# Four of the sample's expert gathers issued ahead of eight of the prompt's

## The chip, the cores and the metric

The kernel runs on the 8 cores of one Trainium2 chip. Every core runs the same program on its own share of the tokens, and no core waits for another. The metric is the device time in microseconds (us) of the slowest core.

## The reference

One encoder layer is applied to a prompt of 256 tokens and to a sample of 1024 tokens, with shared weights and width 1024. A norm and one input projection feed neighbourhood attention and a two-way state-space mixer; their outputs go through an output projection and are added to the input. Then comes the part that the change touches, a retrieval of experts:

```python
qry = (xb @ w_query).reshape(t, PEER_HEADS, 2, PEER_D_KEY)
s = jnp.einsum('thzk,hznk->thzn', qry, sub_keys)
sv, si = lax.top_k(s, PEER_TOPK)
...
u = expert_u[idx]
v = expert_v[idx]
act = gelu(jnp.einsum('td,thkd->thk', xb, u)) * gate
return jnp.einsum('thk,thkd->td', act, v)
```

For each token and each of 8 heads, 16 of 16384 experts are chosen by two-stage top-k. Each expert has an up-row u and a down-row v of 1024 float32. The dot product of the token with u, through gelu and times a softmax gate, weighs v in the sum. A last norm ends the layer.

## The kernel before, in words

Each core owns 32 tokens of the prompt and 128 of the sample. Its first half projects, mixes and attends for both. The order of the work on every engine is written out by hand, one call after another; each engine runs its list in order, and semaphores tie the lists together. A small table (T_TABLE) gives the order in which results pass through four PSUM banks called tr.

*Experts of the prompt.* The 32 tokens times 8 heads times 16 experts are laid out as 32 gathers (p = 0 to 31) of 128 rows. A gather of up-rows (`up_rows`, line 691, tile urows, four buffers) and one of down-rows (`down_rows`, line 701, tile vrows, eight buffers) move 0.5 MB each, 4 KB a row. GpSimd issues both. VectorE makes one dot product for each gather of up-rows (`prompt_dot`, line 2428). After 16 of them ScalarE does the gelu (line 1788), and VectorE builds the weights (`prompt_weights`, lines 2435 and 2437). TensorE then sums the down-rows in eight stages of four gathers (`spread_prompt`, line 1225), and VectorE adds each stage's two halves (`prompt_add`, line 2448). The gathers 24 to 27 of the down-rows use the buffers of stage 4 and wait until it is done, 28 to 31 those of stage 5. Stages 4 to 7 need the weights of the second 16 experts.

*Experts of the sample.* The 128 tokens fill the partitions. For each head (n = 2 to 9) and each expert j = 0 to 15, one gather (`both_rows`, line 713, tile rows, a ring of eight buffers) brings the up-row and the down-row of the chosen expert together, 8 KB a row, 1 MB a gather, 128 gathers in all. VectorE makes the dot product (`dot`, line 2462) in groups of mostly four, for head 2 in groups of 1, 1, 2, 4, 4, 4. ScalarE makes gelu (line 1817), weight (line 1820) and a diagonal matrix (line 1826), and TensorE multiplies the down-rows by it into a sum in PSUM (`spread_pick`, line 1287). This frees the ring's buffer, and the gather eight places later waits for it. The first four gathers wait only for the indices. The next four also wait for stage 7 of the prompt, as their buffers lie where vrows lies.

*Indices.* They come from VectorE: `first_half(n)` gives those of j = 0 to 7 (its last instruction is line 2371), `second_half(n)` those of j = 8 to 15. The scores that they need come from TensorE (query product line 1266, score line 1277, weights wq loaded by the sync engine's queue) and ScalarE (lines 1798, 1804). Around the border VectorE's list reads:

```python
first_half(NP)
prompt_dot(30)
prompt_dot(31)
prompt_weights(1)
...
prompt_add(7, 1)
second_half(NP)
gates(NP)
```

*The border on GpSimd.* Its list ends with a hand-written mix of `up_rows` and `down_rows`, the last calls being `up_rows(31)`, `down_rows(23)`, then `down_rows(24)` to `down_rows(31)`, and then a loop over all heads n and all j of `both_rows(n, j)`. RING is 8 and NP is 2. Gathers of GpSimd go through one DMA queue (q0), the loads of the sync engine through another (q1); both run on the core's 16 DMA engines.

Of the kernel before, what the change touches and what calls it, by code (L numbers as in the profile page):

```python
# [25 lines left out]
TOPK = 16  # L26
# [77 lines left out]
NP = 2  # L104
# [94 lines left out]
def t_last(names):  # L199
# [3 lines left out]


AT = {
    "consts": 104896, "ones": 186464, "ncol": 142944, "taps": 151360, "cbias": 160544, "xraw": 204320, "sq": 151520,
    "sq_sum": 173664, "h0_hi": 45664, "h0_lo": 59104, "h1_hi": 26752, "h1_lo": 108000, "h2_hi": 87936, "h2_lo": 122784,
    "rstd": 137568, "wraw": 221152, "w_hi": 178112, "w_lo": 143168, "xp1": 84832, "xcb1": 186976, "xp2": 64096,
    "xcb2": 151520, "bown": 165344, "cT": 158912, "zT": 21536, "qT": 167104, "kO": 43584, "kN": 97856, "kP0": 17024,
    "kP1": 17024, "vst1": 21536, "vst2": 122784, "vO": 102720, "vN": 173888, "vp0": 201856, "vp1": 151520, "dtT1": 16608,  # L210
    "dtT2": 17024, "dt": 177568, "adt": 16608, "dbias": 203904, "alog": 171392, "btw": 217312, "dt_raw": 170976,
    "dt_u": 157696, "dt_t": 158112, "dt_t2": 155232, "dt_s": 21120, "dt_prod": 217536, "adt_btw": 17024, "far": 160608,
    "wst": 160256, "dirw": 16512, "grow": 104768, "ms": 45664, "mp": 21536, "drow": 43584, "nrow": 219104, "btok1": 17024,
    "btok2": 45664, "xw1": 102720, "xw2": 211936, "state1": 80736, "state2": 124640, "gate_s": 24704, "gate_p": 201856,
    "sums_s": 41536, "sums_p": 155648, "xtok_s": 175520, "xtok_p": 161248, "yn_s": 227296, "yn_p": 17024, "m_s": 72544,
    "m_p": 163296, "seg_s": 195712, "seg_p": 23584, "cb_s": 21536, "cb_p": 23584, "tmp_s": 45664, "tmp_p": 17024,
    "junk2_s": 24704, "junk2_p": 17024, "ssq2_s": 50272, "ssq2_p": 24608, "bias0": 64096, "bias1": 66912, "bias2": 69216,
    "bias3": 28800, "bias4": 31104, "bias5": 33408, "bias6": 35712, "bias7": 68192, "biasP": 84832, "logits": 45664,
    "probs": 151360, "probsT": 220128, "logitsP": 19072, "probsP": 161248, "probsTP": 199808, "top": 107968,
    "total": 87904, "inv": 186304, "mixS": 50272, "mixP": 175520, "part_p": 169792, "stream0": 71520, "stream1": 186336,  # L220
    "wo0": 24704, "wo1": 112096, "wo2": 182208, "wo3": 143168, "wo4": 131808, "wo5": 163008, "wo6": 87936, "wo7": 93760,
    "ffn_p": 163008, "ffn_s": 147264, "wrow": 32896, "xo_p": 60000, "xo_s": 178112, "hf_p": 169792, "hf_s": 49280,
    "hT_s": 182240, "hT_p": 210912, "junk": 116192, "junk_p": 173888, "wq0": 155968, "wq1": 54368, "wq2": 36992,
    "wq3": 41088, "wq4": 32896, "wq5": 225248, "wq6": 28800, "wq7": 64096, "wq8": 45184, "wq9": 24704, "wq10": 93760,
    "wq11": 112096, "wq12": 221152, "wq13": 131808, "wq14": 87904, "wq15": 135904, "keysT": 16512, "iota": 142944,
    "pick_of": 177984, "urows": 71520, "vrows": 186336, "acc_p": 108000, "qyS": 97856, "qyP": 206816, "sc_s": 129760,
    "rest": 128736, "sv": 102048, "si": 102176, "sif": 102304, "cand": 162112, "crest": 161888, "cidx": 101824,
    "cjunk": 92032, "cv": 102432, "ci": 161024, "cif": 102496, "idxf": 160960, "idx": 53376, "ex": 102560, "neg": 102624,
    "den": 160928, "pgate": 162336, "dots": 161248, "a": 58464, "diag": 36992, "diag_p": 124640, "ssq": 28800,
    "ssq_ffn": 162976, "idxh": 161088, "idx_p": 101568, "wo_p": 186336, "h_own": 190336, "qpart": 202720, "fold": 142976,  # L230
    "r_tok": 186368, "r_diag": 171808, "by_token": 160576, "by_query": 161216, "rows0": 68192, "rows1": 76384,
    "rows2": 143168, "rows3": 151360, "rows4": 186336, "rows5": 194528, "rows6": 202720, "rows7": 210912,
}


def encoder_layer(nc, xT, x_own, norm_col, w_in, bias_s, bias_p, conv_w, conv_b, dt_bias, a_log, d_row, ssd_norm,
# [15 lines left out]
    RING, GROUP = 8, 4  # L252
# [3 lines left out]
    with ExitStack() as ctx:  # L256
# [5 lines left out]
        ones = sb("ones", [P, P])  # L262
        ncol, taps, cbias = sb("ncol", [P, KD]), sb("taps", [P, CORES * CONV_TAPS]), sb("cbias", [P, CORES])
        xraw, sq, sq_sum = sb("xraw", [P, KD, PART]), sb("sq", [P, 2, PART]), sb("sq_sum", [P, PART])
        h_ = [[sb(f"h{s_}_{part}", [P, KD, SEG_N[s_]], F32R) for part in ("hi", "lo")] for s_ in range(3)]
        r_tok, r_diag = sb("r_tok", [P, 3, TILES[1]]), sb("r_diag", [P, PART])
        by_token, by_query = sb("by_token", [P, 4 + WINDOW - 1]), sb("by_query", [P, 2])
        h_own, rstd = sb("h_own", [P, KD, OWN_W]), sb("rstd", [P, COLS])
        wraw = sb("wraw", [P, RAW, D])
# [3 lines left out]
        bown, cT, zT, qT = sb("bown", [P, 2, OWN_W]), sb("cT", [P, 2, OWN_W]), sb("zT", [P, 4, OWN_W]), sb("qT", [P, 4, OWN_W])  # L273
        kO, kN, kP = sb("kO", [P, 4, OWN_KEYS]), sb("kN", [P, 2, PART]), [sb(f"kP{i}", [P, 2, KEYS_P]) for i in range(2)]
        vst1, vst2 = sb("vst1", [P, 2, KEYS_P + CH_S]), sb("vst2", [P, PART])
        vO, vN, v_p = sb("vO", [P, 4, P]), sb("vN", [P, 2, 4, P]), [sb(f"vp{i}", [P, 2, 2 * P]) for i in range(2)]
        dtT = [None, sb("dtT1", [P, NEAR]), sb("dtT2", [P, 2 * PART])]
        dt, adt = sb("dt", [P, SETS, HEADS]), sb("adt", [P, SETS, HEADS])
        dbias, alog, btw = sb("dbias", [P, SETS, HEADS]), sb("alog", [P, SETS, HEADS]), sb("btw", [P, OTHERS_S, OTHERS_S])
        raw, u, t, t2, s = (sb(f"dt_{n}", [P, SETS, HEADS]) for n in ("raw", "u", "t", "t2", "s"))  # L280
        prod = sb("dt_prod", [P, OTHERS_S, HEADS, OTHERS_S])
        adt_btw, far = sb("adt_btw", [P, OTHERS_S, HEADS]), sb("far", [P, OTHERS, HEADS])
        wst, dirw, grow = sb("wst", [P, OTHERS, HEADS]), sb("dirw", [P, 2, OTHERS]), sb("grow", [P, 4, HEADS])
        ms, mp = sb("ms", [P, OTHERS_S, P]), sb("mp", [P, 2, 2, P])
        drow, nrow = sb("drow", [P, SSD_W]), sb("nrow", [P, SSD_W])
# [9 lines left out]
        bias, biasP = [sb(f"bias{i}", [P, KEYS_S]) for i in range(HEADS)], sb("biasP", [P, 2, KEYS_P])  # L295
        logits, probs, probsT = sb("logits", [P, 2, KEYS_S]), sb("probs", [P, 2, KEYS_S]), sb("probsT", [P, 2, WINDOW * P])
        logitsP, probsP, probsTP = (sb(n, [P, 2, KEYS_P]) for n in ("logitsP", "probsP", "probsTP"))
        top, total, inv = sb("top", [P, 2]), sb("total", [P, 2]), sb("inv", [P, 2])
        mixS, mixP, part_p = sb("mixS", [P, KD, P]), sb("mixP", [P, KD, CH_P]), sb("part_p", [P, D])
        wo_p, stream, wo, wrow = sb("wo_p", [P, KD, D]), [sb(f"stream{i}", [P, STREAM, D]) for i in range(SRING // STREAM)], [sb(f"wo{k}", [P, D]) for k in range(KD)], sb("wrow", [P, D])  # L300
# [353 lines left out]
        def _(pool):  # L654
# [40 lines left out]
            def down_rows(p):  # L695
                n, j = divmod(p, TOPK)
                pool.wait_ge(t_done, t_last([("st", 2, i) for i in range(4)]))
                pool.wait_ge(idx_ready, 2 * n + j // (TOPK // 2) + 1)
                if p >= VR:
                    pool.wait_ge(t_done, T_AT[("ps", (p - VR) // VSTAGE, 1)] + 1)  # L700
                pool.indirect_dma_start(out=vrows[:, p % VR], out_offset=None, in_=halves,  # L701
                                        in_offset=bass.IndirectOffsetOnAxis(ap=idx_p[:, 1, n, j:j + 1], axis=0),
                                        bounds_check=2 * N_EXP - 1, oob_is_err=True).then_inc(v_in[p % VR], 16)

            def both_rows(n, j):
                p = pick(n, j)
                if j % (TOPK // 2) == 0:
                    pool.wait_ge(idx_ready, 2 * n + j // (TOPK // 2) + 1)
                if p >= RING:
                    pool.wait_ge(spread, p - RING + 1)  # L710
                elif p >= RING // 2:
                    pool.wait_ge(t_done, t_last([("ps", STAGES - 1, half) for half in range(2)]))
                pool.indirect_dma_start(out=rows[p % RING][:], out_offset=None, in_=experts,  # L713
                                        in_offset=bass.IndirectOffsetOnAxis(ap=idx[:, n, j:j + 1], axis=0),
                                        bounds_check=N_EXP - 1, oob_is_err=True).then_inc(row_in[p % RING], 16)
# [98 lines left out]
            up_rows(30)  # L814
            up_rows(31)
            down_rows(23)
            down_rows(24)
            down_rows(25)
            down_rows(26)
# [3 lines left out]
            down_rows(30)  # L823
            down_rows(31)
            for n in range(NP, NU):
                for j in range(TOPK):
                    both_rows(n, j)

        @block.tensor
# [2073 lines left out]
```

## Time and profile before

| | us |
|---|---|
| median of 3 runs | 865.07 |
| lowest and highest run | 856.59, 907.21 |
| the profiled execution, its own time | 859.1 |
| its span on the slowest core (core 4) | 857.3 |
| spans of its 8 cores | 831.6 to 857.3 |

The profile is one execution. A span runs from the first to the last instruction of a core; the execution's own time has 1.8 us more. PE is TensorE, PEld its weight loads, DVE VectorE, ACT ScalarE, POOL GpSimd. A timeline row gives the start, the duration, the engine, the line, the operation, out<-in, shapes and count, and in brackets how long the engine was idle ahead of it and what ended that. Rows on POOL show the time of issuing a gather, not its transfer. In a stretch view the number beside each engine is its busy time in the stretch; PEclk is the clock granted to TensorE as a share of full speed, the DMA share is the mean busy share of the 16 DMA engines, and the last column is GB/s.

### The profile page before, as it was taken

The numbers are of one execution on the slowest core, as the hardware profiler recorded it, in microseconds if no ns is written. First come the engines' busy times: TensorE is split into PE (matmuls) and PEld (weight loads), VectorE is DVE, ScalarE is ACT, GpSimd is POOL, SyncE is SP. The second block draws the span as 40 slices with busy tenths as digits, with TensorE's granted clock in tenths as the row PEclk, the third lists the DMA queues.
The fourth block names the chain that finished last, engine by engine and source line by source line (L and its number), as shares of the span: only waits on it lengthen the run. The fifth ranks groups of instructions, "written<-read, shape, count | busy, mean of one in ns | idle before, by whom it ended". The sixth has DMA issues, their size and how long they took to land.

```text
span 857.3 us, 9395 instructions; the slowest of 8 cores (831.6 to 857.3 us)
## 1 busy us (share of the span) xinstructions
PE 666.3 (78%) x2870; PEld 428.4 (50%) x2870; DVE 500.3 (58%) x1460; ACT 297.8 (35%) x697; POOL 266.9 (31%) x230
## 2 busy tenths in 40 slices
PE   2998899999999968992367849767678677667684
PEld 2987788898679844560033424323243333323231
DVE  2788853475669885544177445574745647365433
ACT  4758844236434232521032222323231321313223
POOL 2142420000014646330523234332343333343340
PEclk9999999999999988885667788988898888889798
DMA  7454624636898999997899899999999999999993
GB/s 216 106 151 141 180 75 129 195 134 188 268 295 248 303 304 324 321 325 249 266 329 316 277 281 328 334 321 318 338 334 328 336 314 321 338 312 333 325 333 141
DMA packets 48161, 228.82 MB, mean 267 GB/s; under 512 B 6352, under 2 KB 9680, under 8 KB 31600
## 3 DMA queue, kind: packets, MB, share of 16 engines
q0 software_dynamic: 27648, 167.78, 60.1%
q1 hardware_dynamic: 20464, 60.45, 22.8%
q8 instruction: 23, 0.38, 0.2%
q14 instruction: 26, 0.21, 0.1%
HBM read 227.56 MB, written 0.66 MB: 266 GB/s over the span
## 4 chain that ended last, share of the span: by engine, by line
PE 40%; DMA 26%; issue 13%; DVE 8%; POOL 5%; ACT 5%; another core or an unknown queue 0%; SPq 0%; POOLq 0%; DVEq 0%; ACTq 0%
DMA rows<-in_experts,idx 18%; PE acc L844 17%; PE tr L1287 10%; DMA urows<-in_experts,idx_p 7%; POOL rows L713 4%; DVE junk L2462 3%; PE acc L849 2%; PE tr L1013 1%; ACT a L1820 1%; DMA xraw<-in_xT 1%; PE sc L844 1%; ACT diag L1826 1%; PE acc L1266 1%; DVE h_lo L2106 1%; PE tr L1193 1%
## 5 line engine op out<-in xcount | busy, mean ns | idle before, releaser
L1287 PE MATMUL tr<-rows,diag 128*128 128x512 f32 x512 | 271.9, 691 | 111.9 <-ACT diag L1826 111.8
L2462 DVE SCALAR_TENSOR_TENSOR junk<-rows,hf_s 128x1024 f32<-128x1024 f32 x128 | 155.2, 1225 | 164.4 <-DMA rows<-in_experts,idx 164.0
L1287 PEld LDWEIGHTS tr<-rows,diag 128*128 128x128 f32 x512 | 110.3, 222 | 261.9 <-issue 132.5
L713 POOL DMA_INDIRECT rows<-in_experts,idx x128 | 151.3, 1182 | 263.9 <-PE tr L1287 204.8
L844 PE MATMUL acc<-h_hi,w_hi 128*128 128x462 f32 (+1 forms) x272 | 105.0, 386 | 17.9 <-DVE h_lo L2106 16.6
L844 PE MATMUL acc<-h_lo,w_hi 128*128 128x462 f32 (+1 forms) x272 | 100.6, 370 | 0.0
L844 PE MATMUL acc<-h_hi,w_lo 128*128 128x462 f32 (+1 forms) x256 | 94.7, 370 | 0.0
L691 POOL DMA_INDIRECT urows<-in_experts,idx_p x32 | 39.6, 1236 | 139.8 <-DVE idx_p L2369 95.5
L844 PEld LDWEIGHTS acc<-h_hi,w_hi 128*128 128x128 f32 x272 | 52.3, 192 | 29.2 <-DVE h_lo L2106 17.0
L1817 ACT ACTIVATE a<-dots 128x4 f32<-128x4 f32 (+2 forms) x38 | 7.7, 203 | 134.5 <-DVEq L2465 134.5
L844 PEld LDWEIGHTS acc<-h_lo,w_hi 128*128 128x128 f32 x272 | 52.5, 193 | 3.7
L1798 ACT ACTIVATE qyS<-acc 128x128 f32<-128x128 f32 x16 | 4.4, 278 | 141.7 <-PE acc L1266 97.7
L2428 DVE SCALAR_TENSOR_TENSOR urows<-urows,hf_p 128x1024 f32<-128x1024 f32 x32 | 39.2, 1224 | 20.9 <-DMA urows<-in_experts,idx_p 19.6
L844 PEld LDWEIGHTS acc<-h_hi,w_lo 128*128 128x128 f32 x256 | 49.1, 192 | 4.0
L1225 PE MATMUL tr<-vrows,diag_p 128*32 128x512 f32 x128 | 24.5, 912 | 34.1 <-issue 18.7
L701 POOL DMA_INDIRECT vrows<-in_experts,idx_p x32 | 34.5, 1079 | 48.8 <-PE tr L1225 38.1
L2172 DVE SCALAR_TENSOR_TENSOR xcb<-xp,taps,xcb 128x420 f32<-128x420 f32 (+1 forms) x48 | 44.6, 929 | 7.6 <-ACT xcb L1607 6.3
L2099 DVE TENSOR_TENSOR w_lo<-wraw,w_hi 128x1024 fp32r<-128x1024 f32 x28 | 35.2, 1256 | 21.4 <-ACT w_hi L1531 21.2
L1531 ACT ACTIVATE w_hi<-wraw 128x1024 fp32r<-128x1024 f32 x30 | 31.6, 1056 | 37.5 <-PE acc L844 26.0
L1826 ACT ACTIVATE diag<-consts,a 128x128 f32<-128x128 f32 x128 | 41.6, 391 | 1.2
L1266 PEld LDWEIGHTS acc<-hT_s,wq 128*128 128x128 f32 x256 | 33.1, 205 | 7.7 <-issue 7.7
L1266 PE MATMUL acc<-hT_s,wq 128*128 128x128 f32 x256 | 33.4, 289 | 0.0
(323 smaller groups left out, 879.9 us busy)
## 6 DMA issues: line engine op xcount, KB each, us to landing
wraw<-in_w_in SPq DMA_DIRECT2D x40, 512.0 KB
stream<-in_w_query SPq DMA_DIRECT2D x16, 512.0 KB, 6.1
wq<-in_w_query SPq DMA_DIRECT2D x16, 512.0 KB, 18.3
wo_p<-in_w_out SPq DMA_DIRECT2D x8, 512.0 KB, 10.3
wo<-in_w_out SPq DMA_DIRECT2D x8, 512.0 KB, 8.0
xraw<-in_xT SPq DMA_DIRECT2D x8, 462.0 KB, 6.2
bias<-in_bias_s SPq DMA_DIRECT2D x8, 288.0 KB, 10.1
rows<-in_experts,idx POOLq DMA_INDIRECT x128, 10.2
```

Source lines behind the costliest of these rows:

```text
L691: pool.indirect_dma_start(out=urows[:, p % UR], out_offset=None, in_=halves, in_offset=bass.IndirectOffsetOnAxis(ap=idx_p[:, 0, n, j:j + 1 ...
L701: pool.indirect_dma_start(out=vrows[:, p % VR], out_offset=None, in_=halves, in_offset=bass.IndirectOffsetOnAxis(ap=idx_p[:, 1, n, j:j + 1 ...
L713: pool.indirect_dma_start(out=rows[p % RING][:], out_offset=None, in_=experts, in_offset=bass.IndirectOffsetOnAxis(ap=idx[:, n, j:j + 1], ...
L844: mm = pe.matmul(bank_of(g)[:, 0:width(g)], w[wi][:, slot(u_), k * P:(k + 1) * P], moving(g, hj, k), start=(k + i == 0), stop=(k == KD - 1 ...
L1266: mm = pe.matmul(q_ps[:, b % 2, 0:CH_S], wq[b][:, k * P:(k + 1) * P], hT_s[:, k], start=(k == 0), stop=(k == KD - 1))
L1287: mm = pe.matmul(st_y[:, h * 512:(h + 1) * 512], diag[:, p % RING], rows[p % RING][:, D + h * 512:D + (h + 1) * 512], start=(p == 0), stop ...
L1531: act.activation(w[0][:, n % WR], wraw[:, u_ % RAW], ACT.Copy).then_inc(w_hi, 1)
L1826: act.activation(diag[:, p % RING], idm, ACT.Copy, scale=a[:, n, j:j + 1]).then_inc(diag_ready, 1)
L2099: dve.tensor_tensor(w[1][:, n % WR], wraw[:, u_ % RAW], w[0][:, n % WR].bitcast(F32), ALU.subtract).then_inc(w_lo, 1)
L2172: ins = dve.scalar_tensor_tensor(out, src[:, j:j + width], tap, out, ALU.mult, ALU.add)
L2428: dve.scalar_tensor_tensor(urows[:, p % UR], urows[:, p % UR], 1.0, hf["p"][:], ALU.mult, ALU.mult, accum_out=dots[:, n, j:j + 1]).then_in ...
L2462: own.add(dve.scalar_tensor_tensor(junk[:, p % 2], rows[p % RING][:, 0:D], 1.0, hf["s"][:], ALU.mult, ALU.mult, accum_out=dots[:, n, j:j + ...
```

## The change

Four calls are put between `down_rows(23)` and `down_rows(24)` in GpSimd's list, and the loop at its end leaves these four out. What each call waits for is unchanged. The table of fixed addresses in the on-chip memory (AT, which gives every tile its place) is replaced by another one in which tiles lie at other places; sizes and the waits in the code are the same.

```diff
@@ AT: every address differs, three lines of it @@
-    "r_tok": 186368, "r_diag": 171808, "by_token": 160576, "by_query": 161216, "rows0": 68192, "rows1": 76384,
-    "rows2": 143168, "rows3": 151360, "rows4": 186336, "rows5": 194528, "rows6": 202720, "rows7": 210912,
...
+    "rows0": 22880, "rows1": 215904, "rows2": 80544, "rows3": 114944, "rows4": 47456, "rows5": 31072, "rows6": 55648,
+    "rows7": 39264,
...
@@ block.gpsimd @@
             up_rows(30)
             up_rows(31)
             down_rows(23)
+            both_rows(NP, 0)
+            both_rows(NP, 1)
+            both_rows(NP, 2)
+            both_rows(NP, 3)
             down_rows(24)
             down_rows(25)
             down_rows(26)
...
             down_rows(30)
             down_rows(31)
             for n in range(NP, NU):
-                for j in range(TOPK):
+                for j in range(RING // 2 if n == NP else 0, TOPK):
                     both_rows(n, j)
```

## Rows read from the trace of the kernel before

**Rows 1.** The cores of the profiled execution: span of each, mean granted clock.
```profile
...
core 4: 857.3 us, clock 0.885
core 5: 855.9 us, clock 0.877
...
core 7: 855.0 us, clock 0.888
...
```

**Rows 2.** Stretch view, core 4, the long stream; columns in its first line.
```profile
core 4: us, PE busy (x) PEld busy (x) DVE busy (x) ACT busy (x) POOL busy (x), PEclk, DMA share, GB/s
500.00:840.00 340.00, 245.54 (x614) 114.04 (x612) 184.27 (x653) 88.63 (x285) 124.61 (x104) 0.87 0.98 326
```

**Rows 3.** Waits of core 4 from 500 to 857 us, longest first.
```profile
...
POOL rows L713 <- PE tr L1287: 164.7, 33, 12.8
DVE junk L2462 <- DMA rows<-in_experts,idx: 147.1, 80, 6.5
...
```

**Rows 4.** Timeline, GpSimd, core 4: start, duration, instruction, idle before it.
```profile
...
407.60 1.00 POOL L701 DMA_INDIRECT vrows<-in_experts,idx_p  x1 [32.49 <-PE tr L1225]
...
416.76 1.01 POOL L701 DMA_INDIRECT vrows<-in_experts,idx_p  x1 [0.30 <-issue]
418.07 1.01 POOL L713 DMA_INDIRECT rows<-in_experts,idx  x1 [0.30 <-issue]
...
430.98 1.01 POOL L713 DMA_INDIRECT rows<-in_experts,idx  x1 [7.96 <-PE tr L1225]
...
447.54 1.01 POOL L713 DMA_INDIRECT rows<-in_experts,idx  x1 [11.58 <-PE tr L1287]
...
```

**Rows 5.** Timeline, VectorE, core 4.
```profile
...
391.81 0.17 DVE L2371 CAST idx<-idxf 128x8 uint32<-128x8 f32 x1
...
400.43 1.23 DVE L2428 SCALAR_TENSOR_TENSOR urows<-urows,hf_p 128x1024 f32<-128x1024 f32 x1 [1.83 <-DMA urows<-in_experts,idx_p]
...
440.56 1.22 DVE L2462 SCALAR_TENSOR_TENSOR junk<-rows,hf_s 128x1024 f32<-128x1024 f32 x1
...
465.35 1.23 DVE L2462 SCALAR_TENSOR_TENSOR junk<-rows,hf_s 128x1024 f32<-128x1024 f32 x1 [1.41 <-DMA rows<-in_experts,idx]
...
```

**Rows 6.** Timeline, TensorE, core 4.
```profile
...
403.05 5.84 PE L1225 MATMUL tr<-vrows,diag_p 128*32 128x512 f32 x32 [15.97 <-issue]
419.60 3.64 PE L1225 MATMUL tr<-vrows,diag_p 128*32 128x512 f32 x16 [10.71 <-DMA vrows<-in_experts,idx_p]
426.81 3.36 PE L1225 MATMUL tr<-vrows,diag_p 128*32 128x512 f32 x16 [3.56 <-DMA vrows<-in_experts,idx_p]
...
```

**Rows 7.** Stretch view, core 4, the gap and the rows after it.
```profile
...
395.00:415.00 20.00, 5.84 (x32) 1.47 (x32) 6.09 (x10) 0.21 (x1) 5.88 (x6) 0.61 0.55 181
430.00:450.00 20.00, 12.89 (x50) 8.26 (x47) 14.87 (x86) 7.17 (x18) 5.08 (x5) 0.64 0.98 329
...
```

**Rows 8.** DMA queues from 392 to 402 us: packets, MB, share of 16 engines.
```profile
...
q1 hardware_dynamic: 707, 2.56, 70.1%
q0 software_dynamic: 128, 0.45, 14.8%
...
```

**Rows 9.** DMA queues from 410 to 420 us.
```profile
...
q0 software_dynamic: 742, 2.73, 94.1%
...
```

**Rows 10.** DMA queues from 430 to 450 us.
```profile
...
q0 software_dynamic: 907, 6.56, 98.3%
...
```

**Rows 11.** Stretch view of the gap on cores 5 and 7.
```profile
...
core 5: us, PE busy (x) PEld busy (x) DVE busy (x) ACT busy (x) POOL busy (x), PEclk, DMA share, GB/s
395.00:415.00 20.00, 6.41 (x32) 1.57 (x32) 6.08 (x10) 0.21 (x1) 6.01 (x6) 0.55 0.61 202
...
core 7: us, PE busy (x) PEld busy (x) DVE busy (x) ACT busy (x) POOL busy (x), PEclk, DMA share, GB/s
395.00:415.00 20.00, 6.50 (x32) 1.57 (x32) 10.10 (x47) 1.31 (x2) 3.89 (x4) 0.66 0.65 224
...
```

**Rows 12.** The dot products of the sample's rows (line 2462).
```profile
...
L2462 DVE SCALAR_TENSOR_TENSOR junk<-rows,hf_s x128: 1208/1226/1255, 440.6 to 844.0; 128x1024 f32<-128x1024 f32 x128
...
```

More of the change, by code:

```diff
@@ L205 @@
 AT = {
[L206 to L230, printed above, removed]
@@ L231 @@
-    "r_tok": 186368, "r_diag": 171808, "by_token": 160576, "by_query": 161216, "rows0": 68192, "rows1": 76384,
-    "rows2": 143168, "rows3": 151360, "rows4": 186336, "rows5": 194528, "rows6": 202720, "rows7": 210912,
+    "consts": 131872, "ones": 221952, "ncol": 31744, "taps": 131136, "cbias": 131296, "xraw": 16544, "sq": 81376,
+    "sq_sum": 141472, "h0_hi": 143328, "h0_lo": 85088, "h1_hi": 160896, "h1_lo": 196128, "h2_hi": 181056, "h2_lo": 114144,
+    "rstd": 175680, "wraw": 105952, "w_hi": 212960, "w_lo": 70624, "xp1": 192448, "xcb1": 31776, "xp2": 82912,
@@ new lines @@
+    "xcb2": 98560, "bown": 211616, "cT": 139040, "zT": 181568, "qT": 67936, "kO": 156768, "kN": 20640, "kP0": 65888,
+    "kP1": 141280, "vst1": 31776, "vst2": 18784, "vO": 210912, "vN": 118240, "vp0": 59520, "vp1": 103904, "dtT1": 227648,
+    "dtT2": 100192, "dt": 224000, "adt": 221536, "dbias": 223168, "alog": 224832, "btw": 222240, "dt_raw": 224416,
+    "dt_u": 223584, "dt_t": 222464, "dt_t2": 136768, "dt_s": 31328, "dt_prod": 137472, "adt_btw": 52864, "far": 222880,
+    "wst": 195840, "dirw": 63616, "grow": 131744, "ms": 49280, "mp": 35136, "drow": 156800, "nrow": 225248,
@@ new lines @@
+    "btok1": 51328, "btok2": 49280, "xw1": 49280, "xw2": 41120, "state1": 43136, "state2": 24352, "gate_s": 158848,
+    "gate_p": 47232, "sums_s": 227296, "sums_p": 129088, "xtok_s": 98528, "xtok_p": 63840, "yn_s": 194080, "yn_p": 57472,
+    "m_s": 55424, "m_p": 65888, "seg_s": 184256, "seg_p": 37184, "cb_s": 210912, "cb_p": 158336, "tmp_s": 80672,
+    "tmp_p": 31776, "junk2_s": 24352, "junk2_p": 210912, "ssq2_s": 28960, "ssq2_p": 221408, "bias0": 193536,
+    "bias1": 181184, "bias2": 221792, "bias3": 98560, "bias4": 200416, "bias5": 129024, "bias6": 111360, "bias7": 221792,
@@ new lines @@
+    "biasP": 79328, "logits": 24352, "probs": 106752, "probsT": 72032, "logitsP": 61568, "probsP": 63840,
+    "probsTP": 65888, "top": 128960, "total": 131360, "inv": 98528, "mixS": 102656, "mixP": 130112, "part_p": 63840,
+    "stream0": 140384, "stream1": 20640, "wo0": 206816, "wo1": 212960, "wo2": 202720, "wo3": 225248, "wo4": 114144,
+    "wo5": 122336, "wo6": 183840, "wo7": 187936, "ffn_p": 78816, "ffn_s": 84640, "wrow": 18784, "xo_p": 134944,
+    "xo_s": 169056, "hf_p": 63840, "hf_s": 183840, "hT_s": 211808, "hT_p": 129024, "junk": 173152, "junk_p": 221152,
@@ new lines @@
+    "wq0": 217056, "wq1": 80544, "wq2": 18784, "wq3": 67936, "wq4": 164960, "wq5": 198624, "wq6": 206816, "wq7": 98560,
+    "wq8": 202720, "wq9": 187936, "wq10": 156768, "wq11": 102656, "wq12": 106752, "wq13": 72032, "wq14": 225248,
+    "wq15": 110848, "keysT": 90336, "iota": 131520, "pick_of": 131392, "urows": 140384, "vrows": 31072, "acc_p": 160864,
+    "qyS": 76768, "qyP": 80672, "sc_s": 16736, "rest": 224096, "sv": 128192, "si": 128416, "sif": 225120, "cand": 127072,
+    "crest": 16512, "cidx": 183616, "cjunk": 78816, "cv": 183552, "ci": 128352, "cif": 128544, "idxf": 183488,
@@ L233 @@
+    "idx": 76128, "ex": 128608, "neg": 128672, "den": 128320, "pgate": 126432, "dots": 127552, "a": 88736, "diag": 194528,
+    "diag_p": 192032, "ssq": 67936, "ssq_ffn": 128928, "idxh": 80544, "idx_p": 127296, "wo_p": 16512, "h_own": 100576,
+    "qpart": 37024, "fold": 16512, "r_tok": 221440, "r_diag": 137184, "by_token": 131328, "by_query": 128992,
+    "rows0": 22880, "rows1": 215904, "rows2": 80544, "rows3": 114944, "rows4": 47456, "rows5": 31072, "rows6": 55648,
+    "rows7": 39264,
 }
```

## The prediction, made before the changed kernel was run

> **What bounds the kernel now.** I read the spans of the cores first: cores 4, 5 and 7 end within 2.3 us of each other, core 4 last at 857.3 us [rows 1], so a change has to help all three, and one that costs any of them may show. Then the stretch view. From 500 to 840 us the DMA engines are busy 0.98 of the time at 326 GB/s, while TensorE is busy 245.5 of 340 us and VectorE 184.3 [rows 2]. Then the waits: VectorE waited 147.1 us for gathered rows to land, and GpSimd waited 164.7 us for TensorE to give a buffer of the ring of eight back before it could issue the next gather [rows 3]. So the sample's expert stage is a closed loop with eight buffers, in which the transfer is the slowest station: a row pair of 1 MB passes about every 3.2 us (1.049 MB at 326 GB/s, [rows 2]). A start of this loop that comes later moves the end by nearly as much; one that comes earlier helps only if data are then asked for sooner.
>
> Last I read the border between the prompt's and the sample's experts. On core 4 the DMA engines are busy only 0.55 of the 20 us from 395 to 415 [rows 7]: 0.45 x 20 = 9.0 us of idle engines. The index for the sample's first eight rows is ready at 392.0 [rows 5], and nothing is asked of it until 418.07, because GpSimd stood for 32.49 us ahead of the prompt's 24th down-row (counted from 0) until 407.60 [rows 4]. That is the gap that the change reaches.
>
> **The change part by part.** *Moved: four gathers (n = 2, j = 0 to 3), 1.049 MB each.* They have one wait, for the first half of the indices. It ends at 392.0, after GpSimd went idle. Each takes 1.01 us and is issued 1.31 us after the one before (416.76 to 418.07, [rows 4]), so they go out from 392 to about 397. Behind them in GpSimd's order stand the eight down-row gathers, then the sample's gathers 4 to 7. The first of the down-rows waits for stage 4 of the prompt's sum, which starts at 403.05 [rows 6] and needs the prompt's second weights. VectorE makes the indices (392.0) before the last prompt dot products (400.43) [rows 5] in its own order, so the added wait always ends before that other one. Cost in GpSimd's time: nothing, hidden in the 32.49 us. If that cover were gone it would be 4 x 1.31 = 5.2 us.
>
> *What stands in the DMA queue.* Four row pairs are 4.19 MB. Alone in their queue, 6.56 MB took 98.3% of 20 us [rows 10], which makes 12.6 us for the four. The gap holds 9.0 us [rows 7]. So 12.6 - 9.0 = 3.6 us of them are still in the engines when the down-rows come, and the down-rows follow in the same queue. On cores 5 and 7 the gap is 0.39 x 20 = 7.8 and 0.35 x 20 = 7.0 us [rows 11], and the remainders are 4.8 and 5.6 us. The bounds are 0 (the engines let the down-rows pass, or drain everything in the gap) and 12.6 us (nothing fits in the gap). I take the middle numbers because the queue is the same for both.
>
> *What the down-rows carry.* Stage 6 of the prompt's sum waited 10.71 us for them and stage 7 another 3.56 us, until 426.81 [rows 6]; these two waits are the ones that end last here. Behind stage 7 stand, all by order of the program: the additions on VectorE, the second half of the sample's indices, the softmax of the gates, the first dot product at 440.56, which did not wait for its rows [rows 5], and GpSimd's gathers 4 to 7 from 430.98 and gather 8 at 447.54, the latter held 11.58 us by the first spread on TensorE [rows 4]. So rows 0 to 3 landing earlier frees nothing: their reader was late for other reasons. All of this moves by the lateness of stage 7, +3.6 us on core 4.
>
> *Where the filled gap goes.* Before, rows 0 to 3 kept the engines busy until rows 4 to 7 were asked for. Now the queue runs empty after the last down-row: from 426.8 + 3.6 = 430.4 to 431.0 + 3.6 = 434.6, 4.2 us. Rows 4 to 7 then take 12.6 us, to 447.2, and gather 8 comes at 447.5 + 3.6 = 451.1: 3.9 us more. That is 8.1 us of new idle time against 9.0 filled, a gain of 0.9 us if a restart were free. It is not: the first four down-rows, issued from 407.60 to about 411.5, were all there at 419.60 [rows 4, 6], 12.0 us for 2.10 MB that need 7.2 us at the rate of 2.73 MB in 9.4 us [rows 9]. The other 4.8 us are lag and the slowest engine. One or two restarts eat the 0.9 us and most of the 3.6. At 465.35 VectorE waits for a row for the first time in this stage [rows 5]; from there the loop carries the lateness to the end. I take +3.6 us for the step; the ends are -0.9 and +4.8.
>
> *Queue of the sync engine.* Between 392 and 402 us the query weights held 70.1% of the engines' time and the gathers 14.8% [rows 8]. The moved rows compete with the weights, 2.56 MB. The next product with such weights stands behind stage 7 in TensorE's order, over 25 us later: nothing.
>
> *The new table of addresses.* It adds no instruction and no wait. The 128 dot products, over eight buffers at eight places, took 1208 to 1255 ns [rows 12]; the spread of 4% bounds what an address could do, and on an engine that is busy 184 of 340 us it is nothing, either way.
>
> *One rule against the row.* The row says that the reader of the moved gathers waits for something else [rows 5]. The Trainium skill says under "Rules for kernel authors" of the page "DMA: Bandwidth & Descriptors" to issue a transfer early, do other work, and wait late. By that rule alone the 9.0 us come back. The same page, under "Queues, rings and completion order", has each engine consume one ring in order, which speaks for the delay of the down-rows. Only the changed kernel can say which weighs more here.
>
> **The sum.** Core 4: 857.3 + 3.6 = 860.9. Cores 5 and 7: 855.9 + 4.8 = 860.7, 855.0 + 5.6 = 860.6 [rows 1, 11]. The slowest core moves by 3.6 us, and the profiled execution would take 859.1 + 3.6 = 862.7 us. The median of the three runs shown, 865.07, is 6.0 above the profiled one; on its scale it is 868.7. The profiled one lies nearer to the lowest run (856.59), so I take the middle between the two scales: 866 us. The likeliest case's own range is 860 to 872.
>
> **The rivals.**
> 1. *The bandwidth comes back.* If the stage is limited by bytes alone from here on, the 9.0 us of filled gap are gained: 850.1 on the profiled scale. For it: 0.98 of busy DMA [rows 2]. Against it: gather 8 is released by a spread on TensorE, not by a transfer [rows 4]. The rule of the Trainium skill named above stands on this rival's side.
> 2. *Nothing is delayed and nothing gained.* The down-rows are served beside the moved rows and stage 7 stays at 426.8. Then gather 8 stays at 447.5, and the engines are idle ahead of it rather than in the gap; the best that is left is the 0.9 us: 858.2. For it: two to three microseconds of remainder are little beside the lag of 4.8. Against it: the same queue, and a gap of 7.0 us on core 7.
> 3. *The last prompt up-rows are late.* The last up-row lands at 400.43 [rows 5], eight microseconds after the first moved gather could be issued. It is ahead of them in its queue, which had only 14.8% of the engines [rows 8]. If the engines did not keep that order, it would land up to 12.6 us later, and the weights, stage 4 and all that follows with it: 859.1 + 12.6 = 871.7, on the median's scale 877.7, 1.5% slower. It decides as soon as the last dot product starts after 401. Against it: one queue.
> 4. *The move does nothing*, if GpSimd reached the moved gathers only with the down-rows. Excluded by [rows 4, 5]: it is idle when the index comes.
>
> **How the numbers follow.** The forecast 0.62; rival 1 0.10; rival 2 0.16; rival 3 0.08; 0.04 for a run that is off for none of these reasons. The range of 80% is 854 to 879: it takes in rival 3 on the median's scale and rival 2, and leaves out most of rival 1. No case reaches 2% (17 us), which is about what a measurement of this kernel can tell from no change: rival 1 is 1.0%, rival 3 1.5%. Only rival 3 together with the remainder, or an unlucky set of runs (they span 50 us), gives more. Faster 0.03, within 2% 0.91, slower 0.06.
>
> **What would show it.** Four gathers on GpSimd between 392 and 397 us; the share of busy DMA from 395 to 415 near 1.0 instead of 0.55; stage 7 on TensorE about 3.6 us later; a new gap in the DMA share about 431 to 436 and a smaller one before gather 8; gather 8 near 451; the first dot product of the sample still without a wait for rows. The prediction is wrong if stage 7 does not move, if gather 8 comes at 447.5 or before, if the last prompt dot product starts later than 401, or if the lateness at gather 8 is gone again by the end.

## The result and the profile after

Over 42 runs of each, side by side, the changed kernel took 870.21 us on the median (857.49 to 909.8), the kernel before 865.34 us (852.33 to 907.21). The ratio is 1.0058, with a 95% interval from 1.0029 to 1.0086: slower by 0.6%, 4.9 us between the medians, well inside the 2% at which a change of this kernel counts as a difference. The medians hold every run, the ratios of this document only those in which no die of four cores was held back by a lower granted clock, as one was in the profiled executions of this kernel and of the one before. The forecast was 866 us, the middle of two scales, with 3.6 us for the change itself. The profiled execution took 867.92 us, with these spans (view of the cores):

```profile
...
core 4: 848.5 us, clock 0.904
core 5: 853.0 us, clock 0.893
core 6: 866.1 us, clock 0.874
core 7: 861.7 us, clock 0.878
...
```

The two profiled executions differ in more than the change: core 6 ran here at a granted clock of 0.874 against 0.899 before, core 4 at 0.904 against 0.885 [rows 1]. So 866.1 minus 857.3 is not the cost of the change. What can be compared are distances in time inside one core. Core 4 first, on GpSimd:

```profile
...
390.55 1.00 POOL L714 DMA_INDIRECT rows<-in_experts,idx  x1 [18.34 <-DVE idx L2376]
...
394.47 1.01 POOL L714 DMA_INDIRECT rows<-in_experts,idx  x1 [0.30 <-issue]
406.12 1.00 POOL L702 DMA_INDIRECT vrows<-in_experts,idx_p  x1 [10.64 <-PE tr L1230]
...
415.29 1.01 POOL L702 DMA_INDIRECT vrows<-in_experts,idx_p  x1 [0.30 <-issue]
431.47 1.00 POOL L714 DMA_INDIRECT rows<-in_experts,idx  x1 [15.17 <-PE tr L1230]
...
446.78 1.00 POOL L714 DMA_INDIRECT rows<-in_experts,idx  x1 [10.34 <-PE tr L1292]
...
```

The four gathers go out from 390.55 to 394.47, right after the index, and the down-rows follow 10.64 us of waiting later. In [rows 4] all 32.49 us were a wait, and the first of the four stood behind the down-rows. The count from the first down-row's issue is the one to keep. TensorE in the same core:

```profile
...
401.57 5.84 PE L1230 MATMUL tr<-vrows,diag_p 128*32 128x512 f32 x32 [20.17 <-issue]
...
423.66 3.33 PE L1230 MATMUL tr<-vrows,diag_p 128*32 128x512 f32 x16 [16.24 <-DMA vrows<-in_experts,idx_p]
428.73 1.92 PE L1230 MATMUL tr<-vrows,diag_p 128*32 128x512 f32 x16 [1.74 <-DMA vrows<-in_experts,idx_p]
...
```

Stage 7 starts at 428.73, which is 22.6 us after the first down-row was issued (406.12). Before, it was 426.81 - 407.60 = 19.2 us [rows 4, 6]. Stage 6 waited 16.24 us for its rows instead of 10.71, stage 7 only 1.74 instead of 3.56. VectorE:

```profile
...
389.58 0.17 DVE L2376 CAST idx<-idxf 128x8 uint32<-128x8 f32 x1
...
398.95 1.23 DVE L2433 SCALAR_TENSOR_TENSOR urows<-urows,hf_p 128x1024 f32<-128x1024 f32 x1 [2.77 <-DMA urows<-in_experts,idx_p]
...
439.81 1.23 DVE L2467 SCALAR_TENSOR_TENSOR junk<-rows,hf_s 128x1024 f32<-128x1024 f32 x1
...
467.34 1.23 DVE L2467 SCALAR_TENSOR_TENSOR junk<-rows,hf_s 128x1024 f32<-128x1024 f32 x1 [2.77 <-DMA rows<-in_experts,idx]
...
```

The index is there at 389.58 + 0.17, the last up-row's product starts at 398.95, and the first dot product of the sample, 439.81, again shows no wait for its rows, though these had been asked for 49 us earlier. The stretches of [rows 2, 7], now:

```profile
...
395.00:415.00 20.00, 5.84 (x32) 1.49 (x32) 6.03 (x10) 0.21 (x1) 7.52 (x8) 0.59 0.99 332
430.00:450.00 20.00, 12.98 (x57) 7.69 (x50) 16.12 (x90) 7.17 (x18) 6.02 (x6) 0.83 0.64 224
500.00:840.00 340.00, 248.38 (x616) 115.02 (x616) 185.27 (x654) 92.60 (x293) 119.87 (x102) 0.87 0.96 326
...
```

The gap is filled: 0.99 of busy engines from 395 to 415 for 0.55. And there is another one: 0.64 from 430 to 450 for 0.98, 7.2 us of idle engines. It opens even before 430. From 410 to 430 the share is 0.70, another 6.0 us, where it was 0.97 before; core 4, the change first, then the kernel before:

```profile
...
410.00:430.00 20.00, 4.61 (x28) 1.18 (x32) 1.52 (x3) 0.00 (x0) 5.03 (x5) 0.59 0.70 231
...
```

```profile
...
410.00:430.00 20.00, 6.84 (x32) 1.38 (x32) 2.06 (x3) 0.00 (x0) 10.05 (x10) 0.61 0.97 305
...
390.00:500.00 110.00, 65.46 (x208) 30.31 (x209) 54.16 (x233) 20.50 (x62) 34.73 (x33) 0.69 0.89 286
...
```

So more has come back than the 9.0 us that were filled. Over the whole border, 390 to 500 us, the share fell from 0.89 to 0.85 (that line of the change stands below, under two_early_short), 4.4 us more of idle engines. The long stream is what it was, and so are its waits, 156.3 and 141.1 us for 164.7 and 147.1 [rows 3]:

```profile
...
POOL rows L714 <- PE tr L1292: 156.3, 33, 11.7
DVE junk L2467 <- DMA rows<-in_experts,idx: 141.1, 78, 3.4
...
```

### The profile page after: what moved, and what is told of

It is laid out like the page before. It is cut to its first block, busy times and chain, and to the rows that moved or that the text cites. A ratio compares the mean times of both kernels' runs of the same rounds, so it can differ in the third digit from the quotient of the medians.

```text
span 866.1 us, 9395 instructions; the slowest of 8 cores (844.6 to 866.1 us)
## 1 busy us (share of the span) xinstructions
PE 669.8 (77%) x2870; PEld 432.0 (50%) x2870; DVE 499.8 (58%) x1460; ACT 298.0 (34%) x697; POOL 274.9 (32%) x230
## 3 DMA queue, kind: packets, MB, share of 16 engines
q1 hardware_dynamic: 20464, 60.45, 22.6%
## 4 chain that ended last, share of the span: by engine, by line
PE 49%; DMA 21%; issue 10%; DVE 8%; ACT 6%; POOL 4%; another core or an unknown queue 1%; SPq 0%; POOLq 0%; DVEq 0%; ACTq 0%
PE acc L849 17%; DMA rows<-in_experts,idx 16%; PE tr L1292 13%; POOL rows L714 3%; DVE junk L2467 3%; DMA vrows<-in_experts,idx_p 2%; PE tr L1230 2%; PE acc L1271 2%; PE tr L1146 1%; ACT a L1825 1%; PE tr L1018 1%; DMA urows<-in_experts,idx_p 1%; DMA xraw<-in_xT 1%; PE tr L1239 1%; PE acc L854 1%
## 5 line engine op out<-in xcount | busy, mean ns | idle before, releaser
L714 POOL DMA_INDIRECT rows<-in_experts,idx x128 | 158.2, 1236 | 290.0 <-PE tr L1292 204.3
## 6 DMA issues: line engine op xcount, KB each, us to landing
rows<-in_experts,idx POOLq DMA_INDIRECT x128, 10.5
```

## The experiments

All kernels but the one before have the new table of addresses, some with the edits shown. All ratios are to the kernel before, run in the same set, with their 95% intervals. To read the traces by one number each, I took four distances on each of the 8 cores and their means: from the first down-row's issue (gather 24) to stage 7 on TensorE; from there to the sample's gather 4 on GpSimd; from gather 24 to the sample's gather 8; and the idle time of the DMA engines from 390 to 500 us, which is (1 - DMA share) x 110 us of the stretch view.

| kernel | ratio | 24 to stage 7 | stage 7 to gather 4 | 24 to gather 8 | idle, 390 to 500 |
|---|---|---|---|---|---|
| before | 1 | 19.6 | 4.3 | 39.5 | 9.9 |
| the change | 1.0058 | 24.2 | 3.1 | 42.7 | 15.8 |
| change_again | 1.0062 | 26.8 | 3.6 | 45.3 | 14.7 |
| map_only | 1.0016 | 19.9 | 4.4 | 39.2 | 8.9 |
| two_early | 1.0021 | 21.1 | 4.1 | 40.5 | 10.0 |
| four_between | 1.0129 | 30.4 | 4.4 | 50.0 | 18.3 |
| rows45_sooner | 1.0059 | 25.7 | -0.9 | 42.9 | 12.7 |
| chain_old_order | 1.0055 | 19.3 | 3.9 | 30.2 | 11.8 |
| chain_new_order | 1.0141 | 24.2 | 3.5 | 34.3 | 11.8 |
| chain_new_again | 1.0038 | 25.1 | 3.3 | 35.0 | 12.1 |
| chain_dots_early | 1.0017 | 23.3 | 3.7 | 32.1 | 12.9 |
| chain_dots_rows45 | 0.9984 | 25.2 | -0.7 | 31.4 | 8.7 |
| dots_rows45_again | 0.9982 | 23.0 | -1.1 | 30.3 | 7.7 |
| two_early_short | 0.9930 | 19.1 | -2.0 | 29.8 | 4.8 |

Of the four numbers the idle time goes best with the ratio: 4.8 us at 0.9930 and 18.3 us at 1.0129 are the two ends. It does not settle everything: 12.7 us stand beside 1.0059 and 12.9 beside 1.0017. The distances that start at gather 24 do not show it if an edit makes gather 24 itself later.

**map_only.** The order of before, the table of addresses of after. The edit, seen from the changed kernel:

```diff
-            both_rows(NP, 0)
-            both_rows(NP, 1)
-            both_rows(NP, 2)
-            both_rows(NP, 3)
...
-                for j in range(RING // 2 if n == NP else 0, TOPK):
+                for j in range(TOPK):
```

> The order of before with the addresses of after. Theory (the down-rows of stage 7 stand behind the moved rows and start a chain that is late by the remainder): the map costs nothing, ratio to before 0.998 to 1.002. Rival (the new addresses cost the time): ratio 1.004 to 1.008, as for the whole change.

Measured: 1.0016, interval 0.9990 to 1.0042. The second gap is not there (stretch view, core 4, as [rows 7]):

```profile
...
430.00:450.00 20.00, 9.33 (x58) 5.62 (x55) 10.77 (x50) 5.68 (x13) 4.06 (x4) 0.76 1.00 330
...
```

The distances are those of before. So the order, not the table, makes the new gap and the late stage 7. Whether the table costs 0 or up to 3.6 us on the side, this interval does not settle. The opposite test, the new order with the old table, was not run: there rows0 and rows1 lie over the up-rows of the prompt, which are still being read.

**four_between.** The four gathers stand between the down-rows 27 and 28, seen from map_only; the loop at the end leaves them out again.

```diff
             down_rows(27)
+            both_rows(NP, 0)
+            both_rows(NP, 1)
+            both_rows(NP, 2)
+            both_rows(NP, 3)
             down_rows(28)
```

> The four gathers are issued between the down-row gathers 27 and 28, so that nothing fills the gap and stage 7 alone stands behind all four of them. Theory (what starts the chain is the landing of stage 7's rows): stage 6 on time, stage 7 later by up to 12.6 us, and the end later by 9 to 12.6 us, ratio 1.010 to 1.015. Rival (bytes decide, the order inside the stage does not matter): ratio 0.998 to 1.002.

Measured: 1.0129, interval 1.0088 to 1.0169, as expected. TensorE of core 4:

```profile
...
414.44 3.64 PE L1230 MATMUL tr<-vrows,diag_p 128*32 128x512 f32 x16 [8.75 <-DMA vrows<-in_experts,idx_p]
432.38 3.34 PE L1230 MATMUL tr<-vrows,diag_p 128*32 128x512 f32 x16 [14.29 <-DMA vrows<-in_experts,idx_p]
...
```

Stage 6 waited 8.75 us, less than before, and stage 7 another 14.29 us instead of 3.56 [rows 6]. On the mean of the cores the distance to stage 7 grew by 10.8 us, that to gather 8 by 10.5, and the median by 9.7 us (874.36 for 864.62). The 4.19 MB that stand in front of stage 7 come through to the end almost whole. This is the cost that the change pays in part. The profile has 8.4 us more idle engines too, as nothing fills the first gap here and another one opens behind stage 7.

**two_early.** Two of the four go ahead, two stay behind the down-rows. Seen from the changed kernel:

```diff
             both_rows(NP, 0)
             both_rows(NP, 1)
-            both_rows(NP, 2)
-            both_rows(NP, 3)
...
-                for j in range(RING // 2 if n == NP else 0, TOPK):
+                for j in range(2 if n == NP else 0, TOPK):
```

> Only two of the four gathers go ahead of the down-rows, 2.10 MB or 6.3 us of the engines, less than the gap of 7 to 9 us that most cores have. Theory: stage 7 starts no later than before, so the ratio to before is 0.998 to 1.002, and gather 8 is issued when it was. Rival (every gather that is put ahead costs its share): half of the loss of the change, ratio 1.003. Rival (the filled gap is a gain by itself): 0.993, as 6.3 us of transfer are over earlier.

Measured: 1.0021, interval 0.9993 to 1.0049. The rival that wanted a gain of 0.7% is out; between no loss and half a loss the interval does not decide. The cores do: where the first early gather went out 16 to 17 us ahead of the first down-row (cores 3, 4, 6 and 7), stage 7 came after 21.7, 17.0, 15.1 and 21.5 us; on cores 0 and 1, with 7.6 us, after 25.9 and 24.3. Cores 2 and 5 lie between, with 11.1 and 13.9 us, and 23.3 and 19.8. What is left in the queue depends on how long it could drain. And filling the gap was no gain, since half of it came back behind stage 7, 0.75 of busy engines on core 4:

```profile
...
430.00:450.00 20.00, 11.35 (x27) 5.09 (x25) 15.37 (x76) 6.89 (x17) 5.48 (x6) 0.74 0.75 265
...
```

**rows45_sooner.** The changed kernel, with gathers 4 and 5 in buffers over those of stage 6 alone, and waiting for that stage.

```diff
-    "rows0": 22880, "rows1": 215904, "rows2": 80544, "rows3": 114944, "rows4": 47456, "rows5": 31072, "rows6": 55648,
-    "rows7": 39264,
+    "rows0": 22880, "rows1": 215904, "rows2": 80544, "rows3": 114944, "rows4": 31072, "rows5": 39264, "rows6": 47456,
+    "rows7": 55648,
...
-                    pool.wait_ge(t_done, t_last([("ps", STAGES - 1, half) for half in range(2)]))
+                    pool.wait_ge(t_done, t_last([("ps", STAGES - (2 if p < RING // 2 + 2 else 1), half) for half in range(2)]))
```

> The changed order, but the gathers 4 and 5 have buffers over those of stage 6 alone and wait for stage 6 instead of stage 7, so that they are in the queue when the last down-rows land. Theory (the chain from stage 7 to gather 8 decides, and transfers before it are in time anyway): no better than the change, ratio to before 1.003 to 1.008. Rival (the loss of the change is the new gap of the engines after stage 7): the gap is filled for 6.3 us, ratio 0.998 to 1.001.

Measured: 1.0059, interval 1.0030 to 1.0089, the same loss as the change. On TensorE and GpSimd of core 4 one sees that gathers 4 and 6 came 5 us apart, the former released by stage 6:

```profile
...
434.48 3.64 PE L1230 MATMUL tr<-vrows,diag_p 128*32 128x512 f32 x16 [20.65 <-DMA vrows<-in_experts,idx_p]
439.53 3.64 PE L1230 MATMUL tr<-vrows,diag_p 128*32 128x512 f32 x16 [1.41 <-DMA vrows<-in_experts,idx_p]
...
```

```profile
...
438.94 1.00 POOL L714 DMA_INDIRECT rows<-in_experts,idx  x1 [16.85 <-PE tr L1230]
...
443.99 1.00 POOL L714 DMA_INDIRECT rows<-in_experts,idx  x1 [2.74 <-PE tr L1230]
...
```

Gather 4 was issued only 0.6 us before stage 7 started (439.53), since both stages' rows now land close together, so it did not fill 6.3 us but part of that: the idle time from 390 to 500 us fell by 3.1 us on the mean. The time did not fall with it. The distance from gather 24 to gather 8 stayed at 42.9 us, as in the change: a smaller second gap alone, with the path to gather 8 as long as it was, brings nothing that these runs show.

**chain_old_order and chain_new_order.** The work behind stage 7 that doesn't need it is done before stage 6, the same edits on map_only and on the changed kernel.

```diff
@@ VectorE @@
             first_half(NP)
+            second_half(NP)
             prompt_dot(30)
...
             prompt_add(5, 1)
+            gates(NP)
             prompt_add(6, 0)
...
             prompt_add(7, 1)
-            second_half(NP)
-            gates(NP)
@@ TensorE @@
             spread_prompt(5)
+            query(2)
+            query(3)
+            peer_score(NP + 1)
             spread_prompt(6)
             spread_prompt(7)
-            query(2)
-            query(3)
-            peer_score(NP + 1)
@@ ScalarE @@
             prompt_gelu(1)
+            exps(NP)
             query_out(2)
             query_out(3)
             scores_out(NP + 1)
-            exps(NP)
```

> Gathers in the order of before, addresses of after. The second half of the sample's indices, its gates and the next head's query are computed before stage 6 of the prompt's sum, in time in which VectorE, ScalarE and TensorE wait for down-rows anyway. Theory: about 9 us of work leave the path from stage 7 to gather 8, but in this order the engines carry rows 0 to 7 until about 450 us, so the transfers take over as the limit and little is gained: ratio to before 0.996 to 1.001.

> The same shortened path with the gathers in the order of after. Theory (the change loses only because its early rows cannot be used until the path behind stage 7 is through): now gather 8 is issued some 9 us sooner, while rows 4 to 7 are still being carried, and only the gap right behind stage 7 is left: ratio to before 0.996 to 1.000, not above the old order with the same path. Rival (an early gather costs in itself, whatever follows): 0.004 to 0.006 above the old order with the same path.

Measured: 1.0055 (1.0005 to 1.0105) in the old order and 1.0141 (1.0040 to 1.0243) in the new one, both above what I expected. The path did get shorter, gather 8 came 9.3 us sooner after gather 24 than before in the old order and 8.4 us sooner than in the change in the new one. It did not pay. In the old order the engines had been full from 430 to 450 anyway, and still are; in the new order the second gap stands there as in the change, 0.53 (core 4 of each, old order first):

```profile
...
430.00:450.00 20.00, 12.54 (x24) 4.09 (x16) 13.74 (x53) 3.17 (x11) 11.07 (x8) 0.66 0.99 343
...
```

```profile
...
430.00:450.00 20.00, 12.75 (x44) 4.27 (x36) 14.00 (x53) 3.17 (x11) 10.39 (x8) 0.86 0.53 170
...
```

The edits have a cost of their own, which no distance from gather 24 shows. `second_half(NP)` now stands ahead of `prompt_dot(30)` and `prompt_dot(31)`, and with them ahead of the second weights, stage 4 and gather 24. On core 5 of chain_old_order VectorE reads:

```profile
...
393.08 0.17 DVE L2372 CAST idx<-idxf 128x8 uint32<-128x8 f32 x1
...
398.39 0.17 DVE L2372 CAST idx<-idxf 128x8 uint32<-128x8 f32 x1
398.47 1.23 DVE L2429 SCALAR_TENSOR_TENSOR urows<-urows,hf_p 128x1024 f32<-128x1024 f32 x1
...
399.82 1.23 DVE L2429 SCALAR_TENSOR_TENSOR urows<-urows,hf_p 128x1024 f32<-128x1024 f32 x1
...
```

The second half takes 5.3 us, and both dot products follow it without a wait for their rows. The last one was free of a wait on seven of the eight cores here, on four in chain_new_order, and on one in map_only. So part of these 5.3 us, up to all of them on a core, went into the prompt's own path. How much of the loss this makes was not tried, for instance with the second half behind `prompt_dot(31)`.

**chain_new_again.** The same kernel as chain_new_order, as the first interval was 2% wide.

> The kernel of chain_new_order again, whose interval was 2% wide. Its profile had as much idle engine time as that of chain_old_order, 11.8 us on the mean of the cores, for 9.9 before. Theory (the end follows that idle time): ratio to before 1.000 to 1.004. Rival (the early gathers cost beyond the idle time): 1.006 or more.

Measured: 1.0038, interval 0.9988 to 1.0088. This fits the expectation of 1.000 to 1.004; together with the first the two intervals meet between 1.004 and 1.009. The gain that I had expected of the kernel at first shows in neither. Why the old order with the short path was 0.5% slower than before, with 1.9 us more idle engines, is open; part may be the second half ahead of the last prompt dot products, part the 0.0016 of the table.

**chain_dots_early and chain_dots_rows45.** On top of chain_new_order, the dot products of rows 0 to 3 come before the additions of stage 6; then also gathers 4 and 5 as in rows45_sooner.

```diff
             gates(NP)
+            dve.wait_ge(hf_ready, 2)
+            dve.wait_ge(t_taken, t_count(("hs", 1)))
+            for g in range(3):
+                dot(NP, g)
+            first_half(NP + 1)
             prompt_add(6, 0)
...
-"diag": 194528
+"diag": 140384
```

> As chain_new_order, and the dot products of rows 0 to 3 come before the additions of stage 6 on VectorE. Theory: the first spreads start as soon as stage 7 has left the banks, but gather 8 then waits in the queue behind rows 4 to 7, so little more is gained: ratio to before 0.995 to 1.000. Rival (the work between stage 7 and gather 8 still decides): 0.004 or more below chain_new_order.

> As chain_dots_early, and gathers 4 and 5 wait for stage 6 only, as in rows45_sooner. There this brought nothing. Theory: with the path behind stage 7 short, idle engines are what is left to lose, and the two gathers fill 6.3 us of them: ratio to before 0.991 to 0.996, below both kernels. Rival (the gap behind stage 7 costs nothing in any case): as chain_dots_early.

Measured: 1.0017 (0.9965 to 1.0069) and 0.9984 (0.9931 to 1.0037). The first misses its narrow range by little and its interval holds it. Its rival wanted 0.004 or more below chain_new_order, and it is 0.0124 below it in the same set, but only 0.0021 below chain_new_again. The second was expected at 0.991 to 0.996 and came out above, though its profile had 4.2 us less of idle engines than the first.

**dots_rows45_again.** The second one once more.

> The kernel of chain_dots_rows45 again, whose interval held both a gain and a loss. Theory (idle engine time of about 9 us for 10 before): ratio to before 0.996 to 1.000, at least 0.004 below the change. Rival (no better than the change): 1.003 to 1.008.

Measured: 0.9982, interval 0.9952 to 1.0012, as expected this time, and 0.0080 below the change in the same set.

**change_again.** The changed kernel itself.

> The changed kernel itself, beside the others of this call. Theory: ratio to before 1.003 to 1.009, and stage 7 of the prompt's sum starts about 4 us later after the 24th down-row's issue than before. Rival (its loss was the luck of one set of runs): 0.998 to 1.002.

Measured: 1.0062, interval 1.0012 to 1.0112. Stage 7 came 26.8 us after gather 24, 7.2 us later than in the profile before.

**two_early_short.** Three parts together: two gathers ahead, the short path, gathers 4 and 5 waiting for stage 6. Seen from map_only:

```diff
             down_rows(23)
+            both_rows(NP, 0)
+            both_rows(NP, 1)
             down_rows(24)
...
-                    pool.wait_ge(t_done, t_last([("ps", STAGES - 1, half) for half in range(2)]))
+                    pool.wait_ge(t_done, t_last([("ps", STAGES - (2 if p < RING // 2 + 2 else 1), half) for half in range(2)]))
...
-                for j in range(TOPK):
+                for j in range(2 if n == NP else 0, TOPK):
```

with the edits of chain_new_order on the three other engines and the addresses of rows45_sooner.

> Two gathers ahead of the down-rows, the path behind stage 7 shortened as in chain_new_order, gathers 4 and 5 waiting for stage 6 only. Theory (the end follows the idle time of the DMA engines between 390 and 500 us): 6.3 us of the first gap are filled, stage 7 is late by 1 to 2 us at most, and gathers 2 to 5 stand in the queue when the last down-rows land, so there is no second gap. Idle time 4 to 6 us for about 10 before, ratio to before 0.992 to 0.997, below both kernels. Rival (the early gathers never pay): 0.999 to 1.003.

Measured: 0.9930, interval 0.9896 to 0.9964; 851.24 us for 858.34 of the kernel before in the same set. It beats both kernels on the median, that before by 7.1 us and the change (860.94 in this set) by 9.7 us. Its stretch view on core 4, against that of the changed kernel below it:

```profile
...
390.00:500.00 110.00, 71.03 (x226) 31.52 (x227) 62.57 (x256) 22.82 (x71) 42.33 (x37) 0.77 0.98 331
430.00:450.00 20.00, 13.86 (x25) 5.66 (x25) 16.72 (x87) 2.75 (x11) 7.83 (x6) 0.74 0.97 319
...
```

```profile
...
390.00:500.00 110.00, 61.76 (x216) 28.59 (x216) 54.38 (x216) 20.60 (x62) 40.09 (x35) 0.77 0.85 286
...
```

From 390 to 500 us the engines are busy 0.98 of the time for 0.85, and from 430 to 450 they are busy 0.97. GpSimd shows the pieces:

```profile
...
389.17 1.00 POOL L714 DMA_INDIRECT rows<-in_experts,idx  x1 [14.74 <-DVE idx L2374]
...
402.18 1.00 POOL L702 DMA_INDIRECT vrows<-in_experts,idx_p  x1 [10.70 <-PE tr L1228]
...
418.67 1.00 POOL L714 DMA_INDIRECT rows<-in_experts,idx  x1 [3.70 <-PE tr L1228]
...
429.96 1.00 POOL L714 DMA_INDIRECT rows<-in_experts,idx  x1 [2.80 <-PE tr L1290]
...
```

Two gathers from 389.17; down-rows from 402.18; gather 4 at 418.67, released by stage 6, with gathers 2 and 3 just ahead of it in the queue; gather 8 at 429.96, 27.8 us after the first down-row for 40.7 in the change. What this run does not show is that the two early gathers are needed: the short path with gathers 4 and 5 released by stage 6, and no gather ahead, was not run.

## Why the prediction was right, and where it was off

*What bounds the stage.* As read. The stream from 500 us on is unchanged in rate and in waits, and lateness at its start stays: four_between put 10.5 us in at gather 8 and the end was late by 9.7.

*The moved gathers and their wait.* As forecast: issued right after the index, inside GpSimd's idle time.

*The remainder in the queue.* The mechanism is shown, by four_between from one side and by map_only from the other. The size was off. For core 4 the forecast was 3.6 us, and its profile had 22.6 - 19.2 = 3.4. For cores 5 and 7 it was 4.8 and 5.6; they had 23.6 - 21.0 = 2.6 and 23.1 - 20.6 = 2.5, while core 6, forecast by the same rule at 3.6, had 27.6 - 20.2 = 7.4. The cores with the smaller gap did not have the larger delay, so that core 4 came out so near is in part luck. On the mean of the cores it was 4.6 us, in change_again 7.2. I had taken the idle time of one execution as a constant of each core. It moves from one execution to the next with the time between the first early gather and the first down-row, which ran from 7.5 to 17.8 us over the cores in the profile after. Where it was short, stage 7 was mostly later: in change_again four cores with 7.6 to 8.8 us had 26.8 to 29.8 us from gather 24 to stage 7, the three with 14.2 to 16.9 had 23.6 to 26.0, and the last, with 9.8, 26.1. Core 6, the slowest of the profile after, had 7.5 and 27.6; core 7 there, with 7.7 and 23.1, does not fit. So the term was too small on the mean of the cores; that the end is set by the worst core would add to it. The medians are 4.9 us apart, for 3.6. That this spread makes up the difference was not tried by itself.

*All of this moves by the lateness of stage 7.* Here the prediction was off. It had gather 8 at 451, 3.6 us later, and named 447.5 or before as a sign that it is wrong. In the profile after it came at 446.78. Its first down-row was issued 1.5 us earlier than before, but from there to gather 8 passed 40.7 us for 39.9 [rows 4], only 0.7 us more, where stage 7 was 3.4 us late. On the mean of the cores gather 8 was 3.2 us late and stage 7 4.6, in change_again 5.8 and 7.2. The profiles show one cause. In the change TensorE idled only 1.74 us between the two stages. Stage 7 ran at a granted clock of 1.00 and took 1.92 us, while it had 0.55 and 3.36 us before, and gather 4 came 2.7 us after its start for 4.2. Stage 7 before, then stages 6 and 7 of the change (core 4):

```profile
...
426.81:430.17 3.36, 3.36 (x17) 0.73 (x17) 0.69 (x1) 0.00 (x0) 0.00 (x0) 0.55 0.99 341
...
```

```profile
...
423.66:426.99 3.33, 3.33 (x16) 0.65 (x16) 0.69 (x1) 0.00 (x0) 0.00 (x0) 0.57 0.28 114
428.73:430.65 1.92, 1.92 (x17) 0.54 (x17) 0.69 (x1) 0.00 (x0) 0.00 (x0) 1.00 0.00 0
...
```

*Earlier rows free nothing.* Right for this kernel: the first dot product showed no wait before and shows none after. But it was not the whole reason. With the path behind stage 7 shortened by over 8 us the four early gathers still did not pay, with the second gap as large as before (chain_new_order). A smaller gap alone did not pay either (rows45_sooner). Both together, with the dot products of rows 0 to 3 earlier as well, are 0.0080 below the change (dots_rows45_again).

*Where the filled gap goes.* Right in kind, too small in size. I had put the new gap at 4.2 + 3.9 = 8.1 us plus restarts, from the last down-row on. Core 4 has 6.0 + 7.2 = 13.2 us of idle engines from 410 to 450, for 0.6 + 0.4 = 1.0 before. It opens before stage 7 starts: while stage 6 ran, the engines were busy 0.28 of the time, and stage 7's rows were not all there until 428.73. Most engines were done while the last ones still carried them. The net of both gaps is the nearest to what was lost: from 390 to 500 us 4.4 us more idle engines on core 4 and 5.9 on the mean of the cores.

*The weights' queue, the table.* The product behind stage 7 had its weights. The table's cost stays between 0 and 3.6 us, which my 0 does not contradict and the runs do not prove.

*The rivals.* Rival 1, the bandwidth comes back, is out: the gap was filled and the time went up. The rule of the Trainium skill on which it leaned (page "DMA: Bandwidth & Descriptors", "Rules for kernel authors") is to issue early and wait late, for the sake of the overlap. The trace of the change shows the overlap, 0.99 of busy engines in the old gap, and no gain from it, 1.0058 in time. The page's sentence under "Queues, rings and completion order", that an engine consumes one ring in order, agrees with four_between's 14.29 us of wait at stage 7. Rival 2 (no delay) is out by the distance to stage 7. Rival 3, late up-rows: from the issue of the last up-row gather to its dot product passed 26.1 us before, 27.1 in the change and 25.2 in map_only, on the mean of the cores. That is no sign of it. Core 0 alone had 35.3 us for 24.8; one core of one execution does not tell whether the moved rows did that.

## What to carry to other kernels

In this kernel, filling a gap of the transfer engines was worth only what its data allow the next station to do sooner; what stands behind in the same queue pays for it at once. Before a transfer is moved ahead, compare how long the queue has to drain it with how long it takes, on the core with the least time, and move only so much. A gap filled early opens again later unless something is ready to follow: here three edits together, half the early gathers, a shorter path to the next request, and two requests released one stage sooner, made the kernel faster. Half the early gathers alone and the shorter path alone brought nothing, and neither did the third edit on top of the change. Which two of the three would do was not tried. And an edit that shortens one path by moving work ahead of another should be charged to that other path: a distance that starts behind it does not see the cost.

## What the runs showed of the hardware

Two things I had not expected. From 392 to 402 us before, the sync engine's queue had 70.1% of the engines' time and GpSimd's 14.8% [rows 8]. That is no fixed share of the two queues: in the same 10 us of the change, with the moved rows behind the up-rows, GpSimd's queue had 59.0%.

```profile
...
q0 software_dynamic: 316, 1.97, 59.0%
q1 hardware_dynamic: 432, 1.56, 41.9%
...
```

So the 14.8% tell how little GpSimd's queue had left, and the moved rows took time from the weights at once. And one kernel came out at 1.0141 in one set and at 1.0038 in another (chain_new_order, chain_new_again), with 11.8 and 12.1 us of idle engines in its two profiles. The first ratio rests on three of seven runs and the second on eight of thirteen: so few do not settle half a per cent here.
